# A two-mixer encoder block on eight cores: attention reordered, late modulation tiles issued from GpSimd

## The chip, the cores and the metric

The program runs on all 8 cores of one Trainium2 chip (cores 0 to 3 are one die, 4 to 7 the other). Each core computes 128 of the 1024 tokens from start to end and exchanges nothing with the others. The metric is the device time of the slowest core, in microseconds. TensorE is PE in the rows, VectorE is DVE, ScalarE is ACT, GpSimd is POOL, and SyncE's queue of transfers is SPq.

## The reference, cut to what matters

```python
mod = c @ w_ada + b_ada                           # six vectors of 1024
sh1, sc1, gt1, sh2, sc2, gt2 = split(mod, 6)
h = rmsnorm(x, g_mix) * (1 + sc1) + sh1
proj = h @ w_in                                   # q, k, v of 8 + 8 heads, forget logits
log_f = log_sigmoid(proj[..., 3072:] + b_f)
o_sb = stick_breaking(q_sb, k_sb, v_sb)           # causal, products of (1 - beta)
o_fx = forgetting(q_fx, k_fx, v_fx, log_f)        # softmax, bias from cumsum(log_f)
gates = sigmoid(h @ w_gate + b_gate)              # two gates of 1024
merged = gates[:, :1024] * (o_sb @ w_out_sb) + gates[:, 1024:] * (o_fx @ w_out_fox)
x = x + gt1 * (merged @ w_o)
h = rmsnorm(x, g_mlp) * (1 + sc2) + sh2
u = square(relu(h @ w_ff1 + b_ff1))
out = rmsnorm(x + gt2 * (u @ w_ff2 + b_ff2), g_final)
```

All is float32. The sequence and the model width are 1024, a head is 64 wide, the hidden width of the MLP is 4096. Each core owns 64 early and 64 late tokens (`e` is 0 or 1 below), but needs keys and values of all 1024, so it computes `h` and the keys and values for all tokens itself.

## The kernel before, in words

**Arithmetic.** Each float32 operand is split into a high part, rounded to the fast matmul type, and a low part, the rest. One product is three matmuls: high by high, low by high, high by low (`three`, whose lines are L431 to L433). A **block** of work in the prediction is 8 tiles of the contraction by three matmuls of 512 columns, 24 matmuls: half of a pair's keys (`keys(p, hf)`), a pair being two heads; one quarter of the gates (`own_dense("g0")`); the queries of all heads of one mixer; or the values of 128 tokens (`fox_values(tb)`).

**Weights.** They come in quarters of 128 x 1024 floats (512 KB). Quarter i goes by SyncE's queue into a slot of a ring (`load_quarter`, L327). ScalarE writes its high part (`hi_quarters`, L869), VectorE its low part (`lo_quarters`, L1251), PE uses it and counts it in `w_used`. The ring has 6 slots until the last key quarter `k7` is loaded. Eight more lie where the normed tokens `h` are, and may be filled only after `keys(7, 1)`, the last reader of `h`. `ORDER` gives the order in which quarters are loaded, split and used. A quarter may be loaded when the one that is 6 (later 14) ahead of it in its slot is used.

**Late tiles.** Four of the six modulation vectors are needed late. Their weights, 32 tiles of 128 x 1024, go through a ring of three tiles (`ada_late`, L367), and VectorE adds each, times a column of `c`, to a sum (`late_steps`, L1229 for the first of eight and L1232). Tile n may be loaded when step n-3 is done. Before the change the same queue, SyncE's, issues these loads and the weight quarters, in an order written out by hand (`for tiles, quarters in ...`): a load that waits holds all behind it.

**Each engine runs its own list**, in the order of the code, and waits on semaphores. The attention on PE: `scores(p)` (pair p), then `turn_probs(p)` (transposes of the weights, L590), then `values(p)` (L604). Between scores and transposes ScalarE and VectorE make the weights: sigmoids and two scans with products for stick-breaking (`break_sticks`, L1412 and L1414), a maximum, an exponential and a scaling for forgetting (`row_max`, `exps`, `normalize`). Between transposes and values ScalarE copies the turned weights out of PSUM. PE fills both gaps with other work: before the change with the two halves of the next pair's keys, one in each gap.

**Order of PE before.** Keys of pair 0, queries, gate quarter g0, pairs 0 to 2; scores of pair 3, g1, its transposes, first forgetting values, `values(3)`; forget logits, six more blocks of values, forgetting queries, keys 4, g2; pairs 4 to 6; then the projections out, g3, and with pair 7 in between the merge, `w_o` and the MLP.

## Time and profile before

| | us |
|---|---|
| median of 3 runs | 531.45 |
| lowest and highest | 527.94, 535.24 |
| the profiled execution, its own time | 528.61 |
| its span, slowest core (4) | 526.8 |
| spans of the other cores | 511.9 to 523.3 |
| PE busy, of the span | 469.3 (89%) |
| DVE busy | 347.2 (66%) |
| ACT busy | 246.9 (47%) |
| transfers | 98.85 MB, mean 188 GB/s |

The time of an execution is its span and about 1.8 us around it. PE is the busiest engine, but the share is a mean over stages: up to 105 us the tokens are normed and turned; from 105 to 360 us is attention and gates; from 360 us the output projections and the MLP. In the slices of the page each digit is the tenths of a slice of 13.2 us. The granted clock is in tenths of full speed; the transfers' line gives how busy the core's 16 DMA engines were.

### The profile page before, as it was taken

How to read it: one execution, taken by the hardware profiler on the slowest of the kernel's cores; microseconds unless marked ns; L12 is line 12 of the kernel's file. 1: busy time of each engine (PE TensorE's matmuls, PEld its weight loads, DVE VectorE, ACT ScalarE, POOL GpSimd, SP SyncE). 2: the span in 40 equal slices, each digit the busy share in tenths (PEclk: the TensorE clock that was granted, in tenths of full speed). 3: DMA queues.
4: the chain of work that ended last, by engine and by line, in shares of the span. 5: the costliest groups of instructions: out<-in, count | busy, mean ns of one | idle time of the engine just before them, and what ended most of it. 6: DMA issues, size and time to landing. Idle time of an engine off the chain costs nothing.

```text
span 526.8 us, 5836 instructions; the slowest of 8 cores (511.9 to 526.8 us)
## 1 busy us (share of the span) xinstructions
PE 469.3 (89%) x2305; PEld 387.9 (74%) x2313; DVE 347.2 (66%) x423; ACT 246.9 (47%) x338; POOL 3.5 (1%) x13
## 2 busy tenths in 40 slices
PE   1789999968994999999998999999978876979995
PEld 1778888856874878785886877877867665857895
DVE  0765979927759377871603546443869769989994
ACT  4088538415351123502423544332776747667672
POOL 1000000000000000000000000000000000000000
PEclk9989998886885688888999999999999897999999
DMA  7996473674953554760018361015999999999971
GB/s 211 294 304 214 112 208 50 172 182 132 261 188 95 200 160 124 237 218 1 0 49 212 118 209 41 7 35 128 299 324 287 309 300 286 313 315 284 317 270 40
DMA packets 49956, 98.85 MB, mean 188 GB/s; under 512 B 4380, under 2 KB 12650, under 8 KB 49930
## 3 DMA queue, kind: packets, MB, share of 16 engines
q1 hardware_dynamic: 48058, 95.08, 60.5%
q10 hardware_dynamic: 1872, 3.41, 2.6%
q8 instruction: 18, 0.29, 0.2%
q14 instruction: 8, 0.07, 0.0%
HBM read 97.90 MB, written 0.57 MB: 187 GB/s over the span
## 4 chain that ended last, share of the span: by engine, by line
PE 58%; DMA 21%; DVE 11%; ACT 4%; SPq 3%; issue 2%; another core or an unknown queue 1%; DVEq 0%; ACTq 0%
PE ps L431 16%; PE ps L433 15%; PE ps L432 15%; DMA w_raw<-w_in 9%; DMA w_raw<-w_ff 6%; DMA w_raw<-w_o 3%; DMA ada_late<-w_ada 3%; DVE w_lo L1251 3%; PE ps L604 3%; PE ps L590 2%; DVE ada_sum L1232 2%; PE ps L447 2%; ACT w_hi L869 2%; DVE surv_late L1412 1%; PE ps L461 1%
## 5 line engine op out<-in xcount | busy, mean ns | idle before, releaser
L869 ACT ACTIVATE w_hi<-w_raw 128x1024 fp32r<-128x1024 f32 x120 | 124.7, 1058 | 109.9 <-DMA w_raw<-w_in 54.7
L1251 DVE TENSOR_TENSOR w_lo<-w_raw,w_hi 128x1024 fp32r<-128x1024 f32 x120 | 142.1, 1220 | 51.1 <-ACT w_hi L869 49.5
L431 PE MATMUL ps<-w_hi,h_hi 128*128 128x512 f32 x192 | 79.1, 412 | 1.4 <-DVE w_lo L1251 1.4
L432 PE MATMUL ps<-w_lo,h_hi 128*128 128x512 f32 x192 | 77.0, 401 | 0.0
L433 PE MATMUL ps<-w_hi,h_lo 128*128 128x512 f32 x192 | 77.0, 401 | 0.0
L431 PE MATMUL ps<-h_hi,w_hi 128*128 128x512 f32 x128 | 55.6, 434 | 1.0 <-DVE w_lo L1251 1.0
L433 PE MATMUL ps<-h_hi,w_lo 128*128 128x512 f32 x128 | 53.5, 418 | 0.0
L432 PE MATMUL ps<-h_lo,w_hi 128*128 128x512 f32 x128 | 53.4, 417 | 0.0
L431 PEld LDWEIGHTS ps<-w_hi,h_hi 128*128 128x128 f32 x192 | 37.5, 195 | 9.8 <-DVE w_lo L1251 2.3
L433 PEld LDWEIGHTS ps<-w_hi,h_lo 128*128 128x128 f32 x192 | 37.5, 195 | 8.2
L1232 DVE SCALAR_TENSOR_TENSOR ada_sum<-ada_late,cols,ada_sum 128x1024 f32<-128x1024 f32 x28 | 35.9, 1283 | 11.5 <-DMA ada_late<-w_ada 9.8
L432 PEld LDWEIGHTS ps<-w_lo,h_hi 128*128 128x128 f32 x192 | 37.6, 196 | 7.1
L431 PEld LDWEIGHTS ps<-h_hi,w_hi 128*128 128x128 f32 x128 | 26.6, 208 | 6.4 <-issue 1.4
L431 PE MATMUL ps<-w_hi,u_hi 128*128 128x256 f32 (+1 forms) x96 | 30.8, 320 | 0.0
L433 PEld LDWEIGHTS ps<-h_hi,w_lo 128*128 128x128 f32 x128 | 26.4, 206 | 5.7
L433 PE MATMUL ps<-w_hi,u_lo 128*128 128x256 f32 (+1 forms) x96 | 30.6, 318 | 0.0
L432 PE MATMUL ps<-w_lo,u_hi 128*128 128x256 f32 (+1 forms) x96 | 30.6, 318 | 0.0
L432 PEld LDWEIGHTS ps<-h_lo,w_hi 128*128 128x128 f32 x128 | 26.6, 208 | 5.2
L431 PE MATMUL ps<-w_hi,h1o_hi 128*128 128x512 f32 x48 | 21.2, 442 | 7.9 <-DVE w_lo L1251 7.9
L1397 DVE TENSOR_TENSOR k_lo<-ps,k_hi 128x512 fp32r<-128x512 f32 x16 | 11.1, 691 | 25.2 <-ACT k_hi L1000 24.9
L1000 ACT ACTIVATE k_hi<-ps 128x512 fp32r<-128x512 f32 x16 | 9.5, 594 | 34.4 <-PE ps L433 34.4
L604 PEld LDWEIGHTS ps<-wT,v_nat 128*128 128x128 f32 x192 | 24.7, 207 | 0.6
(204 smaller groups left out, 736.1 us busy)
## 6 DMA issues: line engine op xcount, KB each, us to landing
w_raw<-w_ff SPq DMA_DIRECT2D x64, 512.0 KB, 12.8
ada_late<-w_ada SPq DMA_DIRECT2D x32, 512.0 KB, 5.0
w_raw<-w_in SPq DMA_DIRECT2D x24, 512.0 KB, 7.0
w_raw<-w_gate SPq DMA_DIRECT2D x16, 512.0 KB, 8.4
x_in<-x SPq DMA_DIRECT2D x8, 512.0 KB, 18.2
ada_first<-w_ada SPq DMA_DIRECT2D x8, 512.0 KB, 12.2
ada_ring<-w_ada SPq DMA_DIRECT2D x8, 512.0 KB, 6.5
w_raw<-w_o SPq DMA_DIRECT2D x8, 512.0 KB, 16.0
```

Source lines behind the costliest of these rows:

```text
L431: pe.matmul(dst, a[0], b[0], start=start, stop=False)
L432: pe.matmul(dst, a[0], b[1], start=False, stop=False)
L433: return pe.matmul(dst, a[1], b[0], start=False, stop=stop)
L447: mm = pe.matmul(ps[:, bank, col + k:col + k + 1], sums[:, P * k:P * k + P], ones[:, 0:1], start=True, stop=True)
L461: mm = pe.transpose(ps[:, bank + k // 4, P * (k % 4):P * (k % 4) + P], src[:, P * k:P * k + P], ident[:, :])
L590: mm = pe.transpose(ps[:, bank, P * n:P * n + P], src[:, P * n:P * n + P], ident[:, :])
L604: mm = pe.matmul(ps[:, bank, P * e:P * e + P], v_nat[:, kb, P * (p % PAIRS):P * (p % PAIRS) + P], wT[:, kb if e else TB + kb, :], start=kb ...
L869: A(w_hi[s][:, :], w_raw[s][:, :], ACT.Copy).then_inc(w_hi_made, 1)
L1000: A(k_t[0][:, halves[hf]], ps[:, k_bank(p) + hf, :], ACT.Copy).then_inc(k_hi_made, 1)
L1232: V.scalar_tensor_tensor(out=dst[:, :], in0=tile, scalar=ck, in1=dst[:, :], op0=ALU.mult, op1=ALU.add).then_inc(ada_used, 1)
L1251: V.tensor_tensor(w_lo[s][:, :], w_raw[s][:, :], w_hi[s][:, :].bitcast(F32), ALU.subtract).then_inc(w_lo_made, 1)
L1397: V.tensor_tensor(k_t[1][:, halves[hf]], ps[:, k_bank(p) + hf, :], k_t[0][:, halves[hf]].bitcast(F32), ALU.subtract).then_inc(k_copied, 1)
```

## The change

Four things move; no arithmetic is added or taken away.

1. `ORDER` and PE's list: keys run a pair ahead (`keys(1)` before pair 0, `keys(p+2)` in pair p, both halves between scores and transposes); a gate quarter, or half of the forgetting queries, stands between transposes and values; the eight blocks of forgetting values stand in one run after `values(3)`. g2 and half of g3 move into pair 5, the rest of g3 into pair 7.
2. GpSimd issues the late tiles, on its own queue, with the waits they had on SyncE's.
3. VectorE's and ScalarE's lists follow; late steps are spread over pairs 0 to 3, the last twelve lie beside the forgetting values.
4. The forget tables move in SBUF, so their load is in two parts (three pairs, then the fourth into the first one's place).

The diff, cut to the order, the two queues and PE's list:

```diff
-ORDER = (("v_sb", 4), ("k0", 1), ("q_sb", 4), ("g0", 4), ("k1", 1), ("k2", 1), ("k3", 1), ("g1", 4),
-         ("v_fx", 4), ("q_fx", 4), ("k4", 1), ("g2", 4), ("k5", 1), ("k6", 1), ("k7", 1), ("out_sb", 4), ("g3", 4),
-         ("out_fx", 4), ("wo", 8), ("ff1", 32), ("ff2", 32))
+ORDER = (("v_sb", 4), ("k0", 1), ("q_sb", 4), ("k1", 1), ("k2", 1), ("g0", 4), ("k3", 1), ("g1", 4), ("k4", 1),
+         ("q_fx", 2), ("k5", 1), ("q_fx_end", 2), ("v_fx", 4), ("k6", 1), ("g2", 4), ("g3", 2), ("k7", 1), ("g3_end", 2),
+         ("out_sb", 4), ("out_fx", 4), ("wo", 8), ("ff1", 32), ("ff2", 32))
...
-            n, i = 0, 6
-            for tiles, quarters in ((2, 4), (3, 4), (3, 5), (11, 1), (3, 1), (4, 4), (6, 0)):
-                load_late(n, n + tiles)
-                n += tiles
-                for _ in range(quarters):
-                    load_quarter(i)
-                    i += 1
-
+            for i in range(6, FIRST["g2"] + 1):
+                load_quarter(i)
             sp.wait_ge(f_parts_made, 3)
             sp.dma_start(fparts_dram, f_parts[:, :, :]).then_inc(f_stored, 16)
             sp.wait_ge(f_stored, 16)
-            sp.dma_start(k_f[:, :, :], fparts_dram.rearrange("(g h) r t -> (h r) g t", h=2)).then_inc(f_loaded, 16)
-            for i in range(i, FIRST["wo"] + 6):
+            turned = fparts_dram.rearrange("(g h) r t -> (h r) g t", h=2)
+            sp.wait_ge(probs_ready, 2 * PAIRS)
+            sp.dma_start(k_f[:, :, :], turned[:, 0:PAIRS - 1, :]).then_inc(f_loaded, 16)
+            for i in range(FIRST["g2"] + 1, FIRST["k7"]):
+                load_quarter(i)
+
+            sp.wait_ge(scores_done, 2 * PAIRS + 2)
...
+            def load_late(n0, n1):
+
+                for n in range(n0, n1):
+                    if n < 2:
+
+                        pool.wait_ge(ada_used, 2 * KT)
+                    elif n == 2:
+
+                        pool.wait_ge(h1_ready, 2 * KT + 2)
+                    else:
+                        pool.wait_ge(ada_used, 2 * KT + n - ADA_SLOTS + 1)
+                    col = D * (GT1 + n // KT)
+                    pool.dma_start(ada_late[n % ADA_SLOTS][:, :], ada_t[:, n % KT, col:col + D]
+                                 ).then_inc(ada_late_loaded[n % ADA_SLOTS], 16)
+
+            load_late(0, 3)
             pool.wait_ge(v_sb_copied, TB)
             g.memset(q_bd[1][:, :, :, :].bitcast(F32), 0.0).then_inc(q_zeroed, 1)
+            load_late(3, 4 * KT)
...
             pe.wait_ge(shift_copied, 1)
-            own_dense("q_sb", Q_BANKS[0])
-
-            pe.wait_ge(v_sb_copied, TB)
-            own_dense("g0", G_BANKS[0], 0, 2)
+            keys(1, 0)
             turn_queries(0)
-            own_dense("g0", G_BANKS[0], 2, KT)
-
-            for p in range(PAIRS - 1):
+            keys(1, 1)
+
+            for p in range(PAIRS):
                 scores(p)
-                keys(p + 1, 0)
+                if p == PAIRS - 1:
+
+                    pe.wait_ge(mod_made, 3)
+                keys(p + 2, 0)
+                keys(p + 2, 1)
                 turn_probs(p)
-                if p == 1:
-
-                    pe.wait_ge(ada_used, 3 * KT)
-                    mod_sums(7, 0, ada_sum[2])
-                keys(p + 1, 1)
-                if p == 1:
-
+                if p == 0:
+                    own_dense("g0")
+                elif p == 1:
+
+                    pe.wait_ge(gate_copied, 1)
+                    own_dense("g1")
+                elif p == 2:
+
+                    pe.wait_ge(k_copied, 7)
                     pe.wait_ge(ada_used, 4 * KT)
-                    mod_sums(7, KT, ada_sum[3]).then_inc(mod_summed, 1)
+                    mod_sums(SUM_BANK, 0, ada_sum[2])
+                    mod_sums(SUM_BANK, KT, ada_sum[3]).then_inc(mod_summed, 1)
+                    pe.wait_ge(gate_copied, 2)
+                    own_dense("q_fx", 0, KT // 2)
+                else:
+                    own_dense("q_fx", KT // 2, KT)
                 values(p)
-            scores(3)
-            pe.wait_ge(mod_made, 3)
-            own_dense("g1", G_BANKS[1])
-            turn_probs(3)
-
...
-
-            pe.wait_ge(ada_used, N_MOD * KT)
-            mod_sums(7, KT, ada_sum[3]).then_inc(mod_summed, 1)
             forget_logits(0)
             forget_logits(1)
-            for tb in range(2, TB):
+            fox_values(0)
+            turn_queries(1)
+            for tb in range(1, TB):
                 fox_values(tb)
-
...
-            for kt in range(PAIRS):
-                out_tile("out_sb", kt, kt)
+            scores(4)
+            pe.wait_ge(v_fx_copied, 7)
+            keys(6, 0)
+            turn_probs(4)
+            pe.wait_ge(v_fx_copied, TB)
+            keys(6, 1)
+            pe.wait_ge(k_copied, 11)
+            pe.wait_ge(ada_used, N_MOD * KT)
+            mod_sums(SUM_BANK, 0, ada_sum[2])
+            mod_sums(SUM_BANK, KT, ada_sum[3]).then_inc(mod_summed, 1)
+            values(4)
+
+            scores(5)
+            own_dense("g2")
+            turn_probs(5)
+            pe.wait_ge(gate_copied, 3)
+            own_dense("g3", 0, KT // 2)
+            values(5)
+
+            scores(6)
+            pe.wait_ge(mod_made, 4)
+            keys(7, 0)
+            turn_probs(6)
+            keys(7, 1)
+            values(6)
+
+            scores(7)
+            own_dense("g3", KT // 2, KT)
+            sb_out(0)
+            sb_out(1)
+            sb_out(2)
             turn_probs(7)
-            pe.wait_ge(gate_copied, 3)
-            own_dense("g3", G_BANKS[3])
+            sb_out(3)
```

`load_late` is the function that stood in SyncE's part, with `pool` in place of `sp` (L367 becomes L419), and `own_dense` always writes bank 7, so that each user of it waits for the one before to be copied out. On VectorE and ScalarE the calls are the same as before in another order.

**SyncE's queue, from the second weight quarter of the stick-breaking queries on** (the number behind `w_raw` is the slot). Before, quarters 6 to 13 with what stands between them:

```order
L327 DMA w_raw0_77<-w_in 128x2x512
L327 DMA w_raw1_78<-w_in 128x2x512
L327 DMA w_raw2_79<-w_in 128x2x512
L327 DMA w_raw3_80<-w_gate 128x2x512
L367 DMA ada_late2_69<-w_ada 128x1024
L367 DMA ada_late0_67<-w_ada 128x1024
L367 DMA ada_late1_68<-w_ada 128x1024
L327 DMA w_raw4_81<-w_gate 128x2x512
L327 DMA w_raw5_82<-w_gate 128x2x512
L327 DMA w_raw0_77<-w_gate 128x2x512
L327 DMA w_raw1_78<-w_in 128x8x128
```

and with the change, quarters 6 to 14:

```order
L327 DMA w_raw0_77<-w_in 128x2x512
L327 DMA w_raw1_78<-w_in 128x2x512
L327 DMA w_raw2_79<-w_in 128x2x512
L327 DMA w_raw3_80<-w_in 128x8x128
L327 DMA w_raw4_81<-w_in 128x8x128
L327 DMA w_raw5_82<-w_gate 128x2x512
L327 DMA w_raw0_77<-w_gate 128x2x512
L327 DMA w_raw1_78<-w_gate 128x2x512
L327 DMA w_raw2_79<-w_gate 128x2x512
```

The loads of `ada_late`, each of which waits for a step of VectorE, have left the list; on this queue a weight quarter now waits for a free slot only. GpSimd's list has them:

```order
L405 MEMSET q_hi_130 128x1024
L419 DMA ada_late0_67<-w_ada 128x1024
L419 DMA ada_late1_68<-w_ada 128x1024
L419 DMA ada_late2_69<-w_ada 128x1024
L424 MEMSET q_lo_131 128x1024
L419 DMA ada_late0_67<-w_ada 128x1024
L419 DMA ada_late1_68<-w_ada 128x1024
```

It holds two fills of `q_bd` and then nothing but late tiles.

**VectorE around the second stick-breaking pair** (`surv`, `prob`: its weights; `k_lo`: low part of the keys; `o_t`: the outputs of the pair before). Before:

```order
L1436 COPY o_t_133<-ps 64x128 x2
L1251 TENSOR_TENSOR w_lo4_95<-w_raw4_81,w_hi4_109 128x1024
L1232 SCALAR_TENSOR_TENSOR ada_sum0_62<-ada_late1_68,cols_177,ada_sum0_62 128x1024
L1229 TENSOR_SCALAR ada_sum1_63<-ada_late2_69,cols_177 128x1024
L1232 SCALAR_TENSOR_TENSOR ada_sum1_63<-ada_late0_67,cols_177,ada_sum1_63 128x1024
L1232 SCALAR_TENSOR_TENSOR ada_sum1_63<-ada_late1_68,cols_177,ada_sum1_63 128x1024
L1232 SCALAR_TENSOR_TENSOR ada_sum1_63<-ada_late2_69,cols_177,ada_sum1_63 128x1024
L1412 SCALAR_TENSOR_TENSOR surv_late_123<-surv_late_123,ones_171 128x1024
L1414 TENSOR_TENSOR prob_late_121<-prob_late_121,surv_late_123 128x1023
```

and with the change, from the outputs of pair 0 on:

```order
L1468 COPY o_t_133<-ps 64x128 x2
L1480 TENSOR_TENSOR gates_127<-ps,gate_bias_132 128x512
L1283 TENSOR_TENSOR w_lo2_93<-w_raw2_79,w_hi2_107 128x1024
L1283 TENSOR_TENSOR w_lo3_94<-w_raw3_80,w_hi3_108 128x1024
L1444 SCALAR_TENSOR_TENSOR surv_late_123<-surv_late_123,ones_170 128x1024
L1446 TENSOR_TENSOR prob_late_121<-prob_late_121,surv_late_123 128x1023
L1444 SCALAR_TENSOR_TENSOR surv_early_122<-surv_early_122,ones_170 128x512
```

Before, five late steps in a row stood between the outputs of pair 0 and the weights of pair 1, which need them all; now one stands ahead (row 104 of its list) and none between.

**VectorE beside the forgetting values**, with the change:

```order
L1497 CAST f_parts_139<-f_log_136 8x1024
L1264 SCALAR_TENSOR_TENSOR ada_sum0_62<-ada_late1_68,cols_176,ada_sum0_62 128x1024
L1264 SCALAR_TENSOR_TENSOR ada_sum0_62<-ada_late2_69,cols_176,ada_sum0_62 128x1024
L1261 TENSOR_SCALAR ada_sum1_63<-ada_late0_67,cols_176 128x1024
L1264 SCALAR_TENSOR_TENSOR ada_sum1_63<-ada_late1_68,cols_176,ada_sum1_63 128x1024
L1264 SCALAR_TENSOR_TENSOR ada_sum1_63<-ada_late2_69,cols_176,ada_sum1_63 128x1024
L1264 SCALAR_TENSOR_TENSOR ada_sum1_63<-ada_late0_67,cols_176,ada_sum1_63 128x1024
L1264 SCALAR_TENSOR_TENSOR ada_sum1_63<-ada_late1_68,cols_176,ada_sum1_63 128x1024
L1264 SCALAR_TENSOR_TENSOR ada_sum1_63<-ada_late2_69,cols_176,ada_sum1_63 128x1024
L1283 TENSOR_TENSOR w_lo0_91<-w_raw0_77,w_hi0_105 128x1024
L1264 SCALAR_TENSOR_TENSOR ada_sum1_63<-ada_late0_67,cols_176,ada_sum1_63 128x1024
L1264 SCALAR_TENSOR_TENSOR ada_sum1_63<-ada_late1_68,cols_176,ada_sum1_63 128x1024
L1283 TENSOR_TENSOR w_lo1_92<-w_raw1_78,w_hi1_106 128x1024
```

The `CAST` is the last of the forget tables. Behind it ten late steps stand with two weight quarters, and the last row is ahead of the maximum of pair 4's scores. Before, the last steps were spread around `copy_outputs(3)`, ahead of the forget tables.

## Rows read from the trace of the kernel before

**Rows 1.** The page: the span; the granted clock in 40 slices.

```profile
span 526.8 us, 5836 instructions; the slowest of 8 cores (511.9 to 526.8 us)
...
PEclk9989998886885688888999999999999897999999
```

**Rows 2.** Cores: span and mean granted clock.

```profile
core 2: 523.3 us, clock 0.951
...
core 4: 526.8 us, clock 0.912
```

**Rows 3.** Windows of core 4: engines' busy time (count), granted clock, DMA share, GB/s.

```profile
105.40:240.00 134.60, 118.37 (x520) 98.48 (x523) 86.98 (x85) 40.35 (x55) 0.00 (x0) 0.75 0.60 176
...
240.00:359.50 119.50, 117.32 (x543) 90.59 (x545) 47.47 (x60) 44.93 (x65) 0.00 (x0) 0.99 0.26 74
...
360.00:512.00 152.00, 134.64 (x719) 112.58 (x719) 128.98 (x159) 99.05 (x123) 0.00 (x0) 0.97 0.97 297
```

**Rows 4.** Timeline of PE, core 4: start, duration, what; idle time before in brackets.

```profile
105.41 0.43 PE L431 MATMUL ps<-w_hi,h1o_hi 128*128 128x512 f32 x1
...
120.69 0.80 PE L431 MATMUL ps<-w_hi,h1o_hi 128*128 128x512 f32 x1 [6.71 <-DVE w_lo L1251]
...
165.57 1.97 PE L590 MATMUL ps<-ident,prob_late 128*128 128x128 f32 x8 [8.02 <-DVE prob_early L1414]
...
236.64 2.38 PE L447 MATMUL ps<-ones,ada_sum 128*128 128x1 f32 x16 [0.87 <-DVE ada_sum L1232]
...
286.05 0.50 PE L431 MATMUL ps<-w_hi,h1o_hi 128*128 128x512 f32 x1 [1.18 <-DVE w_lo L1251]
...
288.67 0.47 PE L431 MATMUL ps<-h_hi,w_hi 128*128 128x512 f32 x1 [0.98 <-DVE w_lo L1251]
```

**Rows 5.** Timeline of SyncE's queue: a row spans its issues and waits between.

```profile
94.16 14.33 SPq L367 DMA_DIRECT2D ada_late<-w_ada  x3
...
112.08 16.47 SPq L367 DMA_DIRECT2D ada_late<-w_ada  x3
...
142.53 33.71 SPq L367 DMA_DIRECT2D ada_late<-w_ada  x11
```

**Rows 6.** Chain of waits: the first weight load issued once `keys(7, 1)` is done.

```profile
359.54 0.38 SPq L327
```

**Rows 7.** Timeline of PE, one pair of stick-breaking heads at the lower clock.

```profile
127.51 0.43 PE L431 MATMUL ps<-k_hi,q_hi 128*128 128x512 f32 x1
...
138.55 0.53 PE L431 MATMUL ps<-h_hi,w_hi 128*128 128x512 f32 x1
...
144.95 3.37 PE L604 MATMUL ps<-wT,v_nat 128*128 128x128 f32 x24
...
148.06 0.53 PE L431 MATMUL ps<-k_hi,q_hi 128*128 128x512 f32 x1
```

**Rows 8.** Timeline of PE, one pair of forgetting heads at full clock.

```profile
324.28 0.48 PE L431 MATMUL ps<-k_hi,q_hi 128*128 128x512 f32 x1
...
334.95 0.48 PE L431 MATMUL ps<-h_hi,w_hi 128*128 128x512 f32 x1
...
340.51 2.84 PE L604 MATMUL ps<-wT,v_nat 128*128 128x128 f32 x24
...
343.10 0.48 PE L431 MATMUL ps<-k_hi,q_hi 128*128 128x512 f32 x1
```

**Rows 9.** Timeline of PE: the forget logits begin, and what follows them.

```profile
238.88 0.63 PE L665 MATMUL ps<-h_hi,w_f 128*40 128x512 f32 x1
...
247.65 0.39 PE L431 MATMUL ps<-w_hi,h_hi 128*128 128x512 f32 x1
```

**Rows 10.** The late tiles: VectorE's steps on them, and load times.

```profile
L1232 DVE SCALAR_TENSOR_TENSOR ada_sum<-ada_late,cols,ada_sum x28: 1274/1284/1289, 106.9 to 235.3; 128x1024 f32<-128x1024 f32 x28
...
L1229 DVE TENSOR_SCALAR ada_sum<-ada_late,cols x4: 746/750/753, 104.9 to 222.3; 128x1024 f32<-128x1024 f32 x4
...
DMA to landing us min/median/max: 3.6/5.0/12.1
```

More of the change, by code:

```diff
@@ L710, in out_tile @@
                 quarter_ready(i)
+                bank = 0 if name == "out_fx" else 2
                 for hf in range(2):
-                    mm = three(ps[:, hf, :], own(o_split, src_k), weights(i, HALF * hf, HALF), kt == 0, kt == PAIRS - 1)
+                    mm = three(ps[:, bank + hf, :], own(o_split, src_k), weights(i, HALF * hf, HALF), kt == 0, kt == PAIRS - 1)
                     if hf == 0 and name == "out_fx" and kt == PAIRS - 1:
@@ L1526, in _ @@
+            late_steps(30, 32)
+            lo_quarters(31, 32)
+            lo_after = {4: ((32, 34), (34, 37)), 5: ((37, 38), (38, 39)), 6: ((39, 41), (41, 43))}
             for p in range(PAIRS, 2 * PAIRS - 1):
```

367 lines of the change are left out of this document (181 added, 186 removed).

## The prediction

> **What bounds the kernel now.** I read the cores first. The slowest, core 4, has a mean clock of 0.912, core 2 one of 0.951 [rows 2]. The slices show where [rows 1]: up to about 75 us the clock is full, from there to 240 us it stands at 0.8 with dips to 0.5 and 0.6, and later it is full again but for two slices. Core 4 sets the time, so the sum is made on it.
>
> Then the windows by stage [rows 3]. From 360 to 512 us the transfers are busy 0.97 of the time at 297 GB/s: this tail is bound by the weights' bytes, whatever PE does. It begins when `keys(7, 1)` is done, because only then eight more slots may be filled; the first load after it is issued at 359.54 us [rows 6]. A quarter is 0.524 MB, so 1.77 us of that rate. From 105.4 us (the queries' first matmul [rows 4]) to 359.5 us the transfers are busy 0.60, then 0.26 of the time, and PE works or waits. I call this the attention stage; it takes 254.1 us, and what shortens it moves the tail forward.
>
> Last, what PE waits for in the stage [rows 4]: 6.71 us for a low part of gate quarter g0, 8.02 us for the weights of pair 1, and 0.87, 1.18 and 0.98 us, together 17.8 us. The low parts are late because their loads are: SyncE's queue stands 14.33, 16.47 and 33.71 us in runs of late tiles, which wait for VectorE's steps [rows 5], and weight quarters stand behind them. The 8.02 us are VectorE's: it does late steps, and waits for their tiles, ahead of the scans that PE needs. A wait costs twice. In the first half PE is busy for 118.37 us at a mean clock of 0.75 [rows 3], and the slices dip to 0.5 around the waits and 0.8 between; at an even 0.81 the same work takes 118.37 x 0.75 / 0.81 = 109.6 us, so the dips cost 8.8 us. (The 0.81 is the clock to which the 0.8 of the slices answers: a block takes 6.40 us there and 5.56 us at full clock [rows 7, 8].)
>
> **The change part by part, as a new length of the stage.** With nothing waiting, PE's own list is the stage.
>
> *First half, at the lower clock.* One pair before (scores, two blocks of keys, transposes, values) takes 148.06 - 127.51 = 20.55 us, a block 144.95 - 138.55 = 6.40 us [rows 7]. The new list has four such pairs, 4 x 20.55 = 82.2, and six more blocks (queries, two halves of keys 1, g0, g1 and the forgetting queries make 6, as pairs 0 to 3 bring their eight key blocks themselves), 38.4. The sums of the modulation take 2.38 us [rows 4], the query transposes 0.7 (an estimate: a third of the pair's twelve transposes). Sum 123.7 us.
>
> *Second half, at full clock.* Forget logits 247.65 - 238.88 = 8.8 us [rows 9]; eight blocks of values at 340.51 - 334.95 = 5.56 us, 44.5; pairs 4, 5 and 6 at 343.10 - 324.28 = 18.82 us, 56.5 [rows 8]. Pair 5 has g2 and half of g3 where the others have two key blocks, 2.8 us less. `values(6)` lies behind `keys(7, 1)`, 343.10 - 340.51 = 2.6 us less. Sums and query transposes, 2.4 + 0.5. Sum 107.3 us.
>
> *What still waits.* I walked the lists. A quarter may be loaded when the one six ahead is used; in the new order at least 15 us of PE work lie between that and its first use, nearly always over 20, against 3.6 to 12.1 us from issue to landing for tiles of that size [rows 10] and the two splits. The weights of a stick-breaking pair have two blocks ahead of their transposes, 12.8 us at this clock, where one block was just too little when nothing else was late. VectorE's work for a pair, the stage before having 86.98 us of it in 134.6 us [rows 3], fits into 27 us of PE's. One place is tight: `k7` may be loaded only when the first quarter of g2 is used, and ScalarE splits it ahead of `copy_turned(5)`, which PE needs half a block later. I put 2 us there, between 0 and 5. In pair 5 VectorE also splits quarters 34 to 36 ahead of the maximum; g2 covers that.
>
> *The late tiles on GpSimd's queue.* No row shows a load issued by GpSimd. Bounds are the fastest and the slowest load of these tiles from SyncE, 3.6 and 12.1 us, median 5.0 [rows 10]; I take the median, as the same 16 DMA engines carry them and are half idle. The last ten steps are the place that asks for it. VectorE comes to them when the forget tables are made, some 22 us of PE work before `scores(4)` with the tables behind ScalarE's; the ring of three lets three loads in a row show. With steps of 1.28 us [rows 10] and 5 us loads the run takes about 24 us, hidden to within some 2 us: it ends as pair 4's scores do, and a key block covers the softmax. At 3.6 us all is hidden, and at 12.1 us it is the third rival. The Trainium skill (DMA: Bandwidth & Descriptors, Issuing engines are not separate DMA queues) says that issuing from several engines saves only the sequencer's issue time, which is usually small. By that alone the move would give nothing, and the sum would rest on the reordering; here the queue's row of 33.71 us for 11 issues is waiting, not issuing, and the waits leave with the loads.
>
> *Moved at no cost.* g2, g3 and the queries have the same matmuls as before. ScalarE and VectorE make the same calls. The queries now wait for the last stick-breaking values, which VectorE copies while PE does keys 0; without that cover it would be one copy. The second load of the forget table lies behind `scores(4)` and is wanted at pair 7.
>
> *The tail.* `k7` is now quarter 37 and was 35. So two more quarters are in before the tail, and two fewer come in it: 2 x 1.77 = 3.5 us less. The part of PE's list behind `keys(7, 1)` loses half a gate, so PE is no later there.
>
> **The sum.** 123.7 + 107.3 + 2 = 233.0 us for 254.1, 21.1 less, and 3.5 in the tail: 24.6 us less. A second way, from the waits: 17.8 + 8.8, less the half of g3 that moves in (2.8) and less the 2 us, is 21.8 for the stage. The profiled execution would take 528.61 - 24.6 = 504.0 us. The median before is 2.8 us above that execution, so I forecast 506.9 us, rounded to **507**, within 499 to 513 if this case holds.
>
> **The rivals.**
>
> - *VectorE becomes the bound of pairs 0 to 3.* It has 20 late steps, 22 splits and four times the scans in a stage that gets shorter, in one list with waits. For it: 8.02 us at pair 1 were its doing. Against: 65% busy where PE stays at the lower clock. It would show as 2 to 4 us ahead of each pair's transposes, 4 x 3 = 12 us: 519.
> - *GpSimd's loads are slow.* At 12.1 us each the three loads in a row cost 3 x (12.1 - 5.0) = 21 us, some 2 to 5 of which the key block behind `scores(4)` hides: about 17 us, 524. The Trainium skill (SBUF — State Buffer, Who interferes with whom) says that a VectorE copy, cast or tensor_scalar in its two-port mode keeps GpSimd from writing descriptors for its length. By that rule a load would be late by at most such an instruction, and the row that could be one takes 0.75 us [rows 10], once in eight steps, while the other late steps are another form. That gives this rival little.
> - *The slower end: GpSimd's loads take 20 us and more.* Then the run costs 3 x 15 = 45 us ahead of pair 4, and steps of pairs 0 to 3, each allowed only when the third before it is done, begin to hold the scans as before: 507 + 45 - 5 = 547. It decides from where the loss passes the 24.6 us gained, a load of 5 + 24.6 / 3 = 13 us to be no faster than before, about 17 to be slower by over 2%. Against it: no load of these tiles took over 12.1 us, with the queues full.
> - *The lower clock lasts through the stage.* PE gets less rest. The second half would take 107.3 x 6.40 / 5.56 = 123.5, 16 more: 523. Against: PE was busy 117.32 of 119.5 us from 240 us on, at 0.99 [rows 3].
> - *No core is held at the lower clock.* Then all are as core 2: the first half at 123.7 x 5.56 / 6.40 = 107.5, 16 less, and the forget logits about 1 less: 490. For it: core 2's mean of 0.951; against: three runs before lay within 527.94 to 535.24.
>
> That the change does less than it says is in the first rival: loads come early and nobody asks for them earlier.
>
> **How the numbers follow.** Forecast 0.57; VectorE 0.13; slow loads 0.08; slower end 0.05; lower clock throughout 0.08; no lower clock 0.09. The range is 490 to 521: it takes in the forecast and its bounds, the first rival, and half of the last; outside lie the slower end and most of the other two, about 2 in 10. Within 2% of before, which is what a measurement here can tell from no change, begins at 520.8. Faster by over 2% are the forecast, the first rival, no lower clock, and half of the slow loads, since their 17 us need a median at the longest load seen: 0.57 + 0.13 + 0.09 + 0.04 = 0.83. Within 2% are the other half and the lower clock throughout, 0.12. Slower is the slower end, 0.05.
>
> **What would show it.** PE's waits of 6.71 and 8.02 us gone, and no clock of 0.5 between 105 and 240 us. SyncE's queue without long rows of late tiles. `keys(7, 1)` done near 338 us on a core at the lower clock, near 320 us on others; the tail as busy as before. A late tile from GpSimd in 4 to 7 us. Wrong I would be if PE waits ahead of the transposes of pair 4 (slow loads), ahead of those of pairs 1 to 3 (VectorE), or if the tail from `keys(7, 1)` to the end grows.

## The result, and the profile after

The changed kernel takes 489.12 us in the median of its executions, against 529.7 us; their ratio is 0.925, with a 95% interval of 0.917 to 0.933. The forecast was 507, within 490 to 521. The direction was right, but the time lies at the very end of the range: the median is 0.9 us below 490, and the ratio times the 531.45 us that the prediction started from is 491.6. That is where the prediction put its rival "no core is held at the lower clock", which gave 490. One of the four executions, in which cores were held at a lower clock, took 532.57 us, and comparisons here and below leave such executions out. The profiled execution took 489.19 us.

The page of the changed kernel (span; granted clock in 40 slices of 12.2 us), against [rows 1]:

```profile
span 487.0 us, 5851 instructions; the slowest of 8 cores (474.9 to 487.0 us)
...
PEclk9959999999999997999999989999989998999998
```

Between 75 and 240 us the page before had 8, with 5 and 6 between. Now there is 9, and one 7 near 190 us. The cores, against [rows 2]:

```profile
core 2: 479.6 us, clock 0.982
...
core 4: 480.9 us, clock 0.976
core 5: 487.0 us, clock 0.968
```

Core 4 had a clock of 0.912 and now has 0.976, like all others. The windows of the slowest core, 5, with the columns of [rows 3]; 324.4 us is its first `out_fx` load (the one quarter that goes ahead of it, the first load after `keys(7, 1)`, is issued at 324.04 us; on core 4 before that was 359.54 us [rows 6]):

```profile
105.20:240.00 134.80, 134.55 (x669) 109.47 (x668) 88.61 (x88) 55.30 (x74) 11.61 (x22) 0.97 0.59 176
240.00:324.40 84.40, 84.29 (x416) 67.75 (x415) 46.09 (x59) 29.32 (x47) 3.69 (x7) 0.98 0.37 117
324.40:487.00 162.60, 140.93 (x779) 118.15 (x777) 136.76 (x170) 102.91 (x133) 0.00 (x0) 0.97 0.89 275
```

PE is busy for 134.55 of 134.80 us, where it was busy for 118.37 of 134.60, and at a clock of 0.97 where it was 0.75. VectorE's work of the window is the same (88.61 us, before 86.98). What PE waits for in the whole stage and the merge behind it (us in total, times, longest), same core:

```profile
PE ps L767 <- DVE merged L1622: 3.1, 1, 3.1
PE ps L435 <- DVE w_lo L1283: 0.2, 1, 0.2
```

Only the 0.2 us are in the stage (0.2 to 0.8 us on the eight cores); the waits of [rows 4] are gone. The timeline of PE there shows what is left:

```profile
144.83 0.48 PE L435 MATMUL ps<-k_hi,q_hi 128*128 128x512 f32 x1
...
183.40 4.55 PE L451 MATMUL ps<-ones,ada_sum 128*128 128x1 f32 x32
187.82 0.77 PE L435 MATMUL ps<-w_hi,h1o_hi 128*128 128x512 f32 x1
...
283.37 3.63 PE L451 MATMUL ps<-ones,ada_sum 128*128 128x1 f32 x32
```

The first row is the start of the second pair's scores. The sums of the modulation take 4.55 and 3.63 us, in 32 records each; at the end of the first run a matmul takes 0.77 us where 0.39 is usual. The clock around it, windows of 2 us of that core:

```profile
184.00:186.00 2.00, 2.00 (x20) 2.00 (x19) 1.05 (x1) 2.00 (x3) 0.00 (x0) 0.97 0.95 286
186.00:188.00 2.00, 2.00 (x11) 2.00 (x11) 0.01 (x1) 0.25 (x1) 0.00 (x0) 0.50 1.04 398
...
190.00:192.00 2.00, 2.00 (x6) 1.52 (x6) 0.00 (x0) 0.00 (x0) 0.00 (x0) 0.50 0.28 20
192.00:194.00 2.00, 2.00 (x14) 1.76 (x13) 0.00 (x0) 0.00 (x0) 0.00 (x0) 0.82 0.73 238
```

The clock is 0.50, its 1.2 GHz level, for some 6 us, though PE has no idle time there. It falls near 186 us, while the run of one-column matmuls still goes on, and the wide matmuls behind it pay for it. SyncE's queue, against [rows 5], and the load times of the late tiles, against [rows 10]:

```profile
106.76 4.69 SPq L327 DMA_DIRECT2D w_raw<-w_gate  x4
...
142.68 69.64 SPq L327 DMA_DIRECT2D w_raw<-w_in  x11
```

```profile
L419 POOL DMA_DIRECT2D ada_late<-w_ada x32: 527/527/671, 79.2 to 258.6; - x32
...
DMA to landing us min/median/max: 3.8/6.1/12.1
```

The queue now has weights alone, and 69.64 us for 11 quarters is waiting for free slots, not for VectorE. A late tile takes 6.1 us in the median, where 5.0 was forecast.

The stage, from the queries' first matmul to the first `out_fx` load, in us on every core, and the tail from there to the end of the span:

| core | 0 | 1 | 2 | 3 | 4 | 5 | 6 | 7 | mean |
|---|---|---|---|---|---|---|---|---|---|
| stage before | 255.2 | 250.1 | 252.9 | 249.4 | 255.6 | 251.7 | 248.0 | 250.0 | 251.6 |
| stage after | 216.2 | 216.7 | 215.8 | 215.8 | 215.8 | 219.2 | 215.9 | 216.5 | 216.5 |
| tail before | 165.4 | 164.5 | 166.0 | 165.0 | 165.8 | 160.3 | 163.9 | 163.1 | 164.3 |
| tail after | 157.1 | 164.3 | 164.5 | 163.7 | 163.4 | 162.6 | 168.3 | 164.7 | 163.6 |

So by this boundary the stage gave 35.1 us and the tail 0.7. The prediction's boundary is another one, the first load after `keys(7, 1)`. SyncE's queue there, core 4 before and core 5 after:

```profile
359.54 1.41 SPq L327 DMA_DIRECT2D w_raw<-w_gate  x3
360.99 2.95 SPq L327 DMA_DIRECT2D w_raw<-w_out_fox  x4
```

```profile
324.04 0.33 SPq L327 DMA_DIRECT2D w_raw<-w_out_sb  x1
324.42 2.51 SPq L327 DMA_DIRECT2D w_raw<-w_out_fox  x4
```

Three quarters stood ahead of the `out_fx` loads and now one does: these are the two quarters that the prediction takes out of the tail, and the table counts them to the stage. By the prediction's boundary the stage went from 250.2 to 216.1 us in the mean, 34.1 less, and the tail from 165.7 to 164.0, 1.7 less.

### The profile page after: what moved, and what is told of

It reads as the page before. It is cut to its first block, busy times and chain, and to the rows that moved or that the text cites. A ratio compares the mean times of both kernels' runs of the same rounds, so it can differ in the third digit from the quotient of the medians.

```text
span 487.0 us, 5851 instructions; the slowest of 8 cores (474.9 to 487.0 us)
## 1 busy us (share of the span) xinstructions
PE 448.0 (92%) x2313; PEld 371.9 (76%) x2313; DVE 345.2 (71%) x422; ACT 244.5 (50%) x338; POOL 20.4 (4%) x45
## 3 DMA queue, kind: packets, MB, share of 16 engines
q0 software_dynamic: 4608, 16.78, 10.8%
## 4 chain that ended last, share of the span: by engine, by line
PE 71%; DVE 12%; DMA 11%; issue 2%; ACT 2%; SPq 2%; ACTq 0%; DVEq 0%
PE ps L435 19%; PE ps L436 18%; PE ps L437 18%; DMA w_raw<-w_ff 6%; DVE w_lo L1283 5%; PE ps L611 5%; DMA ada_first<-w_ada 3%; PE ps L451 3%; PE ps L597 2%; PE ps L465 1%; DMA w_raw<-w_in 1%; SPq L336 1%; PE ps L496 1%; PE ps L589 1%; PE ps L587 1%
## 5 line engine op out<-in xcount | busy, mean ns | idle before, releaser
L435 PE MATMUL ps<-w_hi,h_hi 128*128 128x512 f32 x192 | 77.4, 403 | 0.8 <-DVE w_lo L1283 0.7
L435 PE MATMUL ps<-h_hi,w_hi 128*128 128x512 f32 x128 | 51.2, 400 | 0.0
L437 PE MATMUL ps<-h_hi,w_lo 128*128 128x512 f32 x128 | 49.9, 390 | 0.0
L436 PE MATMUL ps<-h_lo,w_hi 128*128 128x512 f32 x128 | 49.8, 389 | 0.0
L1264 DVE SCALAR_TENSOR_TENSOR ada_sum<-ada_late,cols,ada_sum 128x1024 f32<-128x1024 f32 x28 | 35.9, 1283 | 15.1 <-DMA ada_late<-w_ada 13.9
L1468 DVE COPY o_t<-ps 64x128 f32<-64x128 f32 x16 | 4.6, 288 | 38.4 <-PE ps L611 38.1
L435 PEld LDWEIGHTS ps<-h_hi,w_hi 128*128 128x128 f32 x128 | 24.1, 188 | 5.0 <-DVE w_lo L1283 0.3
L437 PEld LDWEIGHTS ps<-h_hi,w_lo 128*128 128x128 f32 x128 | 24.0, 188 | 5.1
L436 PEld LDWEIGHTS ps<-h_lo,w_hi 128*128 128x128 f32 x128 | 24.1, 188 | 4.9
L1049 ACT ACTIVATE wT<-ps 128x512 f32<-128x512 f32 x24 | 12.6, 597 | 23.4 <-PE ps L597 23.4
L611 PE MATMUL ps<-wT,v_nat 128*128 128x128 f32 x192 | 24.1, 285 | 0.1
```

The source lines that it names most:

```text
L435: pe.matmul(dst, a[0], b[0], start=start, stop=False)
L436: pe.matmul(dst, a[0], b[1], start=False, stop=False)
L437: return pe.matmul(dst, a[1], b[0], start=False, stop=stop)
L611: mm = pe.matmul(ps[:, bank, P * e:P * e + P], v_nat[:, kb, P * (p % PAIRS):P * (p % PAIRS) + P], wT[:, kb if e else TB + kb, :], start=kb ...
L1049: A(wT[:, 4 * b:4 * b + 4, :], ps[:, bank, :].rearrange("p (n q) -> p n q", q=P), ACT.Copy).then_inc(wT_copied, 1)
L1264: V.scalar_tensor_tensor(out=dst[:, :], in0=tile, scalar=ck, in1=dst[:, :], op0=ALU.mult, op1=ALU.add).then_inc(ada_used, 1)
```

## Experiments

Two theories stood at the start. **Order**: the new order of the attention keeps PE from waiting, and so also from the clock dips behind each wait. **Queue**: late tiles on SyncE's queue held the weights back, and their move to GpSimd gives the time.

**GpSimd's queue alone.** The kernel before, with the late tiles' issues moved to GpSimd:

```diff
-            for tiles, quarters in ((2, 4), (3, 4), (3, 5), (11, 1), (3, 1), (4, 4), (6, 0)):
-                load_late(n, n + tiles)
...
+            for i in range(6, 25):
+                load_quarter(i)
...
+            load_late(0, 3)
             pool.wait_ge(v_sb_copied, TB)
             g.memset(q_bd[1][:, :, :, :].bitcast(F32), 0.0).then_inc(q_zeroed, 1)
+            load_late(3, 4 * KT)
```

> The kernel before with one edit: its late modulation tiles are issued by GpSimd, every engine's order stays. Theory (the order of the attention gives most of the gain, the queue only the wait for the first gate's weights): the wait of 6.71 us ahead of the first gate and the lower clock that follows it go, the wait of about 8 us in the second pair stays, since VectorE still has five late steps ahead of the scans there; 510 to 522 us against about 530, and the lower clock still follows the waits that stay. Rival 1 (the queue is all, SyncE's late tiles held the weights back and the order matters little): within 1% of the changed kernel, 485 to 494 us. Rival 2 (the queue is nothing): 526 to 534 us.

Measured: ratio to before 0.999 (0.993 to 1.005), times of 521.1 to 527.4 us where the kernel before took 522.9 to 527.0 beside it. No gain, as the second rival has it (its 526 to 534 us was the first chip's level); my 510 to 522 us fell. The waits of PE in core 0, first of the kernel before, then of this one, say why:

```profile
PE ps L590 <- DVE prob_early L1414: 13.0, 4, 8.6
PE ps L431 <- DVE w_lo L1251: 12.2, 3, 10.8
PE ps L447 <- DVE ada_sum L1232: 4.2, 1, 4.2
PE ps L431 <- DVE k_lo L1397: 2.7, 1, 2.7
```

```profile
PE ps L588 <- DVE prob_early L1412: 14.4, 4, 8.8
PE ps L429 <- DVE w_lo L1249: 6.3, 5, 2.3
PE ps L445 <- DVE ada_sum L1230: 5.8, 1, 5.8
```

The long wait for a low part is gone (10.8, now at most 2.3 us), as meant. But the sum only goes from 32.1 to 26.5 us, and the stage in the mean of the cores from 251.6 to 249.7: VectorE is behind as before, PE meets it at the scans and at the modulation sums, and the time is the same within half a per cent.

**SyncE again, with the new order.** The changed kernel, its late tiles issued one by one between the weight quarters by SyncE:

```diff
-            load_late(3, 4 * KT)
...
+            for kind, n in (('L', 0), ('L', 1), ('Q', 6), ('Q', 7), ('Q', 8), ('Q', 9), ('L', 2), ('Q', 10), ('Q', 11), ('L', 3),
...
+                load_quarter(n) if kind == 'Q' else load_late(n, n + 1)
```

> The changed kernel with its late tiles issued by SyncE again, one by one between the weight quarters in the order in which their buffers come free. Theory (with this order VectorE has slack, and a queue of their own is not needed): within 1% of the changed kernel's 489 us, 485 to 494. Rival (one queue in order holds the quarters behind each late tile that waits for its buffer): TensorE waits of 1 to 5 us come back at the keys of pairs 2 to 5 with a lower clock after them, 495 to 510 us.

Measured: 485.18 us, ratio to before 0.919 (0.904 to 0.933), stage 216.6 us in the mean, on core 5 one wait of 0.2 us in the stage. GpSimd's queue isn't needed for the gain. What this doesn't test is the old list, in which late tiles stood in runs of up to eleven ahead of the weight quarters, together with the new order of the attention: here they stand one by one where their buffers come free. The 4 us below the changed kernel's first runs may be the chip's alone, as the repetitions below show. From issue to landing a late tile takes on this queue:

```profile
DMA to landing us min/median/max: 3.5/6.5/12.3
```

That is as long as from GpSimd (6.1). So the rise from 5.0 us isn't GpSimd's either; it goes with the new order, perhaps because its loads meet more others, which no run here separates. The Trainium skill (DMA: Bandwidth & Descriptors, Issuing engines are not separate DMA queues) says that loads of all engines run on the same 16 DMA engines, and that several issuers save only issue time, which is usually small; both runs agree with it, by the ratio of 0.999 and by 6.5 beside 6.1 us.

**One block of cover instead of two.** The changed kernel with one block of keys behind the turns:

```diff
                 keys(p + 2, 0)
-                keys(p + 2, 1)
                 turn_probs(p)
+                keys(p + 2, 1)
```

> The changed kernel with the second half of the next-but-one pair's keys behind the turns of the probabilities in pairs 0 to 3, so that the scans have one block of 5.6 us less ahead of the turns. Theory (the two blocks ahead of the turns are what hides the scans): a wait of 1.5 to 4 us ahead of the turns in each of four pairs, 6 to 16 us, and where a wait is long a lower clock after it, 2 to 10 us; 495 to 512 us, against 489. Rival (the cover was not needed, the gain is from the queue and the moved dense blocks): within 1% of 489 us.

Measured: 499.5 us (497.6 to 500.6), ratio 0.945 (0.934 to 0.955) to before; waits on core 5:

```profile
PE ps L597 <- DVE prob_early L1446: 7.8, 4, 3.5
```

and the stage is 229.4 us in the mean, 12.9 more: some 8 us of waits (7.8 to 9.6 on the eight cores), and the other 5 us I put down to the clock that falls behind them, which in windows of 4 us is

```profile
152.00:156.00 4.00, 1.29 (x6) 1.29 (x7) 3.97 (x6) 2.07 (x4) 0.00 (x0) 0.81 0.25 88
156.00:160.00 4.00, 4.00 (x19) 3.53 (x18) 3.90 (x4) 2.67 (x4) 1.06 (x2) 0.76 0.34 90
```

behind the wait of 3.47 us ahead of pair 1. So the second block of cover alone is worth a good third of the stage's gain.

**Five late steps ahead of the scans.** The changed kernel, VectorE's list only:

```diff
             lo_quarters(16, 17)
+            late_steps(10, 15)
             break_sticks(1)
             keys_lo(2, 0)
             keys_lo(2, 1)
-            late_steps(10, 12)
             lo_quarters(17, 20)
-            late_steps(12, 13)
...
-            late_steps(13, 16)
+            late_steps(15, 16)
```

> The changed kernel with five late steps in a row ahead of the scans of the second stick-breaking pair, as the kernel before has them; nothing else moves. Theory (the long wait in that pair is VectorE's list, and the queue that issues the tiles is not it): with the ring of three and some 6 us from issue to landing, the scans end near 162 instead of 156.5 us, TensorE waits 2 to 5 us ahead of the turns of pair 1, a lower clock follows it, stage 219 to 224 us. Rival (VectorE has slack enough now): no wait over 1 us, stage within 1 us of the changed kernel's 216.6.

Measured: a stage of 224.2 us on cores 6 and 7, and of 227.1 and 229.1 us on cores 2 and 3, the four that were not held at a lower clock; that is 8 to 13 more than the changed kernel's 216.5 in the first runs, 7 to 12 more than its 217.6 on this chip. 498.2 us in the one execution that compares. The wait ahead of pair 1 is 7.0 us on cores 6 and 7 and 9.2 and 6.8 us on 2 and 3, longer than the 2 to 5 I expected, and the size of the 8.02 us of [rows 4]. Core 6, first VectorE's timeline, then PE's:

```profile
150.00 1.28 DVE L1264 SCALAR_TENSOR_TENSOR ada_sum<-ada_late,cols,ada_sum 128x1024 f32<-128x1024 f32 x1 [1.92 <-DMA ada_late<-w_ada]
152.23 1.28 DVE L1264 SCALAR_TENSOR_TENSOR ada_sum<-ada_late,cols,ada_sum 128x1024 f32<-128x1024 f32 x1 [0.94 <-DMA ada_late<-w_ada]
153.83 1.28 DVE L1264 SCALAR_TENSOR_TENSOR ada_sum<-ada_late,cols,ada_sum 128x1024 f32<-128x1024 f32 x1 [0.32 <-DMA ada_late<-w_ada]
155.03 2.28 DVE L1444 TENSOR_TENSOR_SCAN surv_late<-surv_late,ones 128x1024 f32<-128x1024 f32 x1
```

```profile
160.49 1.97 PE L597 MATMUL ps<-ident,prob_late 128*128 128x128 f32 x8 [6.96 <-DVE prob_early L1446]
```

```profile
160.00:164.00 4.00, 3.51 (x15) 3.32 (x16) 4.00 (x6) 1.85 (x4) 0.00 (x0) 0.50 0.14 52
```

Five steps and their tiles, then the scans, then PE; and behind the 6.96 us the last fence, a window of 4 us, has the clock at 0.50. So the long wait of pair 1 before goes with the place of the late steps in VectorE's list, with GpSimd's queue (here, and in the first experiment with its 8.8 us) as without it.

**The sums between wide matmuls.** The changed kernel with each sum behind a k-step of the block beside it:

```diff
-                    mod_sums(SUM_BANK, 0, ada_sum[2])
-                    mod_sums(SUM_BANK, KT, ada_sum[3]).then_inc(mod_summed, 1)
                     pe.wait_ge(gate_copied, 2)
-                    own_dense("q_fx", 0, KT // 2)
+                    own_dense("q_fx", 0, KT // 2, 4)
...
+                    for n in range(sums * (k - k0), sums * (k - k0 + 1)):
+                        one_sum(n)
```

and in the same way two sums per step of `keys(6, 1)`.

> The changed kernel with its two runs of 16 modulation sums (32 one-column matmul records in 4.55 and 3.63 us) laid one by one between the matmuls of the half block and the keys that stand beside them. Theory (the clock of 0.50 that follows each run of sums comes from TensorE's array standing nearly idle through them, and a sum between wide matmuls costs no more than its weight load): the clock of 0.50 and 0.57 near 188 and 290 us goes, and 3 to 8 us of the time with it; 481 to 487 us. Rival 1 (the falls of the clock have another cause): the falls stay, 487 to 491 us. Rival 2 (a sum between wide matmuls holds up the weight loads of the next ones): no gain or up to 4 us more, 489 to 493 us, with the clock full.

Measured: 484.11 us, ratio to before 0.916 (0.907 to 0.924). The windows of core 5, where the changed kernel has 0.83 and 0.91:

```profile
180.00:200.00 20.00, 20.00 (x124) 17.39 (x123) 12.42 (x13) 8.30 (x12) 1.75 (x4) 1.00 0.72 211
280.00:300.00 20.00, 20.00 (x117) 16.09 (x116) 10.64 (x17) 7.89 (x13) 0.00 (x0) 1.00 0.54 124
```

The dips are gone and the stage is 214.7 us on the mean core, 1.8 less. That the runs of one-column matmuls bring the fall of the clock is shown; its price is below the 3 to 8 us that I expected.

**The changed kernel once more, on two other chips.**

> The changed kernel once more, beside the three variants of it that follow, on the chip that runs them. If the 485.2 us with SyncE issuing the late tiles and the 484.1 us with the spread sums were gains over it, it takes 488 to 490 us here too; if they were this chip's, 484 to 486.

> The changed kernel once more, beside three variants of it, on the chip that runs them: 486 to 491 us where no core is long at the clock of 0.81, and a stage of 216 to 217 us on each such core.

Measured: stages of 216.7 and 217.6 us in the mean, as in the first runs; executions that compare took 490.47 and 490.69 us, with two or more cores at a mean clock near 0.94. The first expectation made the whole time its test, and 490.47 us would speak for gains; but these cores set that time, so it tells nothing. To compare chips, I take from every run the spans of those cores whose mean clock was 0.96 or more. Their mean is 483.0 us in the first runs of the changed kernel (26 spans), and 478.2 (10) and 478.8 (26) on these two chips. Chips differ by 4 to 5 us here, so the 485.2 and 484.1 us above can't be read as gains over 489.1.

**Both edits together.** Late tiles by SyncE and spread sums, twice:

> The changed kernel with both edits: late tiles on SyncE's queue between the weight quarters, and the modulation sums between wide matmuls. Theory (the two act on different things: the spread sums keep the clock up in the stage, 1.8 us of it in the mean of the cores, and SyncE's queue changes nothing in the stage): stage 214 to 215 us on every core and 2 to 4 us faster than the changed kernel of the same chip. Rival (both gains were the chip's): within 1 us of it.

> The changed kernel with both edits (late tiles by SyncE between the weight quarters, sums between wide matmuls) once more, since in the first try long stretches of lower clock covered the difference. Theory: stage 214.3 to 215 us on every core at full clock against 216.6, and 2 to 4 us faster in the whole. Rival: the tail, bound by its loads, gives the 2 us back, and the whole is within 1 us.

Measured: in the first try (508.2 to 536.7 us) the lower clock covered all. In the second the best executions took 481.94 and 482.53 us; the ratio to before was 0.925 (0.912 to 0.937), no sharper than the changed kernel's own. The mean span of cores at 0.96 or more is 476.7 us (28) against 478.8 (26) of the changed kernel on that chip, 2.1 less; the stage of its two profiled cores at full clock is 214.3 and 214.4 us. The gain is there by the stage; by whole times it isn't proved.

The first try shows something worth more. Cores 2 and 0 of one execution, windows from 40 to 190 us:

```profile
40.00:190.00 150.00, 150.00 (x637) 126.21 (x636) 102.39 (x127) 65.66 (x96) 1.90 (x2) 0.81 0.55 161
```

```profile
40.00:190.00 150.00, 149.76 (x759) 125.18 (x763) 116.25 (x141) 73.33 (x107) 1.92 (x2) 1.00 0.63 185
```

The first is core 2, at 0.81 with PE busy for every one of the 150 us; the second core 0, of the same die, at 1.00 with the same program. Cores 2 to 5 were held so, and had spans of 502.9 to 506.1 us against 481.1 to 485.8 of the others. So the 0.81 is no answer to PE's waits, and the program alone doesn't set it. Later in the same execution the cores weren't apart: from 400 us to the end all eight stood near 0.81, core 0 too:

```profile
400.00:475.00 75.00, 74.94 (x390) 66.31 (x388) 62.63 (x65) 44.77 (x49) 0.00 (x0) 0.81 0.79 257
```

**g3 whole in the tail.** The changed kernel with all of g3 behind the scores of pair 7, k7 two quarters earlier:

```diff
-         ... ("g2", 4), ("g3", 2), ("k7", 1), ("g3_end", 2),
+         ... ("g2", 4), ("k7", 1), ("g3", 4),
...
             pe.wait_ge(gate_copied, 3)
-            own_dense("g3", 0, KT // 2)
             values(5)
```

> The changed kernel with the gate quarter g3 whole behind the scores of pair 7, and k7 loaded two quarters earlier in the list, so that two more quarters of weights are loaded in the tail. Theory of the prediction (the tail is bound by its transfers, 1.77 us a quarter): stage 2.8 us shorter less 1 us for a lost cover of the turned weights in pair 5, tail 3.5 us longer, so 1 to 3 us slower than the changed kernel. Rival (the tail goes at the pace of all eight cores' loads together and two quarters do not show, as the change itself had a tail only 0.6 us shorter in the mean of the cores): within 1 us of it, tail 0 to 1 us longer.

Measured: 492.6 and 496.8 us in the two executions that compare, beside 490.5 of the changed kernel. The loads from the first `out_fx` quarter to the last of the MLP take 140.6 us in the mean, at a tail clock of 0.86 to 0.89; the changed kernel's four cores at the like clock 138.1. That is 2.5 us more. From the first load after `keys(7, 1)`, behind which three quarters stand ahead of `out_fx` here and one in the changed kernel, it is 141.9 against 138.4, 3.5 us more, the price that was reckoned; but single cores spread from 136 to 145 us. The stage, to that first load, is 217.1 us on five cores, 220 on three, and not shorter (215.5 before the edit), because of

```profile
300.25 2.92 PE L611 MATMUL ps<-wT,v_nat 128*128 128x128 f32 x24 [2.77 <-ACT wT L1048]
```

the lost cover, 2.8 us and not 1. The half block between turns and values pays for itself. With 2.8 us saved and 2.8 lost the stage should be as before; it is 1.6 us longer on the five, and I didn't find why.

**Keys of pair 7 in pair 5**, with both edits. The contents of pairs 5 and 6 are exchanged, and the two lists of splits follow:

```diff
             scores(5)
-            own_dense("g2")
+            pe.wait_ge(mod_made, 4)
+            keys(7, 0)
             turn_probs(5)
-            pe.wait_ge(gate_copied, 3)
-            own_dense("g3", 0, KT // 2)
+            keys(7, 1)
             values(5)
```

> The kernel with both edits and the dense work of pairs 5 and 6 exchanged: the keys of pair 7 in pair 5, gate g2 and half of g3 in pair 6; the work is the same. Theory (the loads from out_fx on are held back only because eight slots lie in the normed tokens, whose last reader is the keys of pair 7; the tail is bound by the loads, and TensorE idles some 15 us in it): these loads begin near 298 instead of 317 us, and the whole ends 8 to 15 us earlier, 469 to 477 us, with TensorE busier in the tail. Rival 1 (TensorE's chain of the merge and the MLP sets the tail, the loads are full only because they may): 0 to 4 us faster. Rival 2 (the exchange costs a wait for the quarter behind k7 in pair 5 or 6, with a lower clock after it): the same or up to 5 us slower, with the wait in the trace.

> The kernel with both edits and the keys of pair 7 in pair 5 once more. In the first try the loads of the tail began 15 us earlier, as meant, and ran at 294 instead of 301 to 306 GB/s; spans at like clocks were equal. Theory (TensorE and the loads share the tail nearly evenly, so an earlier start of the loads gives little): 0 to 3 us faster than the kernel with both edits. Rival (at full clock the loads alone bind it): 8 to 15 us faster.

Measured: `keys(7, 1)` is done 197.6 us after the stage begins instead of 214 to 216, with no new wait; none of the first try's executions compares (its best took 489.37 us), and in the second the best take 483.02 and 485.7 us, where the kernel with both edits has 481.94 and 482.53. Spans of cores at 0.96 or more: 476.1 us (32) against 476.7 (28). The loads' stretch, read as in the last experiment, grew from 135.8 to 146.4 us. So 12 to 13 us earlier loads gave under 1 us. Core 5 of this kernel, from its first `out_fx` load to its last weight load:

```profile
304.50:455.90 151.40, 135.87 (x684) 111.95 (x684) 129.98 (x164) 99.93 (x130) 0.00 (x0) 0.95 0.95 288
```

PE is busy for 0.90 of it and the transfers for 0.95. I read this as neither binding alone, so that what one gains the other takes. The 8 to 15 us fell twice, as theory and as rival.

## Why the prediction missed its number

- **The core that the sum was made on. This step failed.** "Core 4 sets the time, so the sum is made on it": its first half was then priced at the lower clock, 20.55 us a pair and 6.40 a block, 123.7 us. In the changed kernel's profile no core was held there, and the half costs 107.5 us by the prediction's own rival. That is 16 of the 18 us between 507 and 489. Measured, from the queries to the forget logits, are 107.3 to 110.5 us, mean 108.4. (Smaller terms nearly cancel: the 2.8 us added for the median above the profiled execution were not there after the change, 489.12 beside 489.19, and the tail gave less.) The same rows held the warning: core 2 at a clock of 0.951 was only 3.5 us shorter [rows 2]. Its waits in the stage, and those of core 4, read now:

```profile
PE ps L590 <- DVE prob_early L1414: 14.1, 4, 8.5
PE ps L431 <- DVE w_lo L1251: 10.7, 3, 9.3
PE ps L447 <- DVE ada_sum L1232: 4.5, 1, 4.5
PE ps L431 <- DVE k_lo L1397: 2.9, 1, 2.9
```

```profile
PE ps L431 <- DVE w_lo L1251: 8.9, 3, 6.7
PE ps L590 <- DVE prob_early L1414: 8.5, 3, 8.0
PE ps L447 <- DVE ada_sum L1232: 0.9, 1, 0.9
```

  Core 2 waits 32.2 us, core 4 18.3, and in the first half PE is busy for 104.71 us on the one and 118.37 on the other: what the lower clock added, 13.7 us, came out of the waits, 13.9. So PE's waits, all of them for VectorE, took up the difference, and the stage of core 4 was only 2.7 us longer than that of core 2. The other cores bear this out: 4 and 5, both held, waited 18.3 and 13.0 us and had stages of 253.7 us in the mean, the six others 24.6 to 32.2 us and 250.9. So the full-clock cores had more to give than core 4: 32.2 us of waits and at most 10.5 of dips (104.71 us at 0.90; an upper bound, since a block takes 6.40 us at 0.81 and 5.56 at full clock [rows 7, 8], less than in proportion). After the change nothing is left in which the lower clock can hide: in the execution with cores 2 to 5 held, above, both edits in it, it added 10.8 us to the stage, though it ended near 190 us there, and 12.6 ahead of it, where it began near 40 us and before the change only near 80. Over whole spans the hiding doesn't show. On the third chip the cores of the kernel before at a mean clock of 0.89 to 0.92 took 528.9 us (16 spans) against 513.3 (26) at 0.95 and more, and those of the changed kernel at 0.87 to 0.89 505.7 (10) against 478.8 (26): 15.6 and 26.9 us, but for a clock that is 0.05 and 0.10 lower. These 505.7 us lie near the forecast, 504.0 for the profiled execution; but where in their spans these cores were held wasn't profiled, so that the forecast fits a core held as core 4 was is likely and not shown.
- **The rest of the stage** stands. With the full-clock half the sum gives 107.5 + 106.3 + 2 = 215.8 us; measured by the prediction's boundary are 215.4 to 218.8, mean 216.1. The forget logits take 7.5 us (215.74 to 223.21 us on core 5), as forecast for full clock.
- **The sums of the modulation** were under-priced, 2.38 us twice: the row of [rows 4] held 16 of the set's 32 records. They take 4.55 and 3.63 us, and a clock of 0.50 follows. It showed 1.8 us when the sums were spread.
- **What still waits**, 2 us at `copy_turned(5)`, was 0 to 0.6 us; all waits of the stage are 0.2 to 0.8. This and the sums cancel, so the good total of the stage is partly luck.
- **Late tiles on GpSimd**, 5.0 us reckoned, 6.1 measured; the run of ten steps was hidden as forecast. But the move isn't what took the waits away. The prediction let them "leave with the loads"; the first two experiments show that moving the loads alone gains nothing, and that with the new order either queue will do; the experiments with one block of cover and with five steps ahead of the scans show 12.9 and 8 to 13 us of the 35. What took the long wait for a low part away (9.3 us on core 2) was not tested by itself: GpSimd's queue alone cut it too, and VectorE was then late elsewhere.
- **The tail**, 3.5 us less, gave 1.7 in the means by the prediction's boundary. The mean rate of its loads fell from 303 to 298 GB/s, with a transfer share of 0.99 and then 0.97. The experiment with g3 in the tail gives the two quarters their 3.5 us, with single cores scattering by 9; where the rest went in the change itself I can't settle, since a tail of one core varies by more. The premise, a tail "bound by the weights' bytes, whatever PE does", doesn't hold for the kernel with both edits: loads that began 12 us earlier gave under 1 us.
- **VectorE as the bound of pairs 0 to 3** (12 us) didn't come; cutting the cover by one block gave it, 12.9 us.

Summed for a full-clock core like core 2: 32.2 us of waits and 10.5 of dips, less 2.8 for half of g3 and about 3 (an estimate: 6 us at half the clock) for the dips that the sums still make, is 36.9; its stage went from 252.9 to 215.8, 37.1 less. With 10.5 an upper bound and the sums' dips worth 1.8 us in the experiment, so close an agreement is partly luck.

## What to carry to other kernels

When the slowest core of a profiled execution runs at another clock than the rest, make the sum on an undisturbed core too: where PE waits for another engine, a lower clock of PE hides in the waits, and a change that takes the waits away can be worth more on the cores at full clock than the slow core shows. A queue that stands for 30 us behind waiting loads looks like the cause and may be only where the waiting shows; here moving it left VectorE as late as before, while two blocks of cover and late steps out of the scans' way each took 8 us or more of waits and low clock away. A run of matmuls of one column counts as busy, and here the clock still fell to 0.50 with it; put between wide ones, it stayed at 1.00.

## What was unexpected of the hardware

- Cores stood at a granted clock of 0.81 in pairs (0 and 1, 2 and 3, 4 and 5, 6 and 7) for 150 us or so, while the other pair of the same die stood at 1.00 in the same dense work; in the last 75 us of one execution all eight did. The Trainium skill (TensorE: Matmul & The Clock Gate, Seeing it yourself) tells of a peak-current limit that takes the whole die to 13/16 of the clock, which is 0.81. The level agrees; that it is always the whole die doesn't, by cores 0 and 2 above. What sets it off I don't know. It came and went between executions of nearly every kernel here (the four executions with one block of cover had none).
- The clock fell to 0.50 in or behind a run of 32 one-column matmul records with no idle time of PE, and stayed full when the same matmuls stood between wide ones.
- The loads of the tails moved 295 to 308 GB/s per core, in the mean of the cores, in every kernel, and starting them 12 us earlier lengthened their stretch by 10.6 us.
